# New instruction orders for the mixer phase of a two-phase decoder layer, a float32 mask table, and TensorE transposes for the attention output of the last two tiles

## What was changed

All orders are replaced, LATE now has one for every engine, the sliding-window mask table `am` and two small VectorE copies become float32 tensor-tensor operations (the copies are additions of a zero tile), four transposes on TensorE and a ScalarE copy (piece I) replace the transposing DMA of the attention output for tiles 6 and 7, `w_out` is loaded after the key transposes of tile 0, two norm-weight loads move, and in the MLP phase the squares of the next tile's norm are issued half a subtile earlier.

```diff
@@ -45,20 +45,20 @@
 
 FIRST = {
     "pe": """
-T-4 T-3 T-2 T-1 f0 f1 T0 v0 v1 v2 q0 q1 f2 f3 v3 j0 j1 j2 q2 T1 ak q3 g0 g1 g2 T2 T3 j3 g3 av
+T-4 T-3 T-2 T-1 f0 f1 v0 v1 v2 v3 f2 T0 j0 f3 j1 T1 j2 ak q0 j3 q1 g0 g1 g2 g3 T2 T3 q2 q3 av
 """,
     "act": """
-n-4 n-3 T-4 n-2 n-1 T-3 T-2 T-1 n0 f0 f1 v0 v1 v2 n1 e0 e1 f2 f3 n2 v3 j0 j1 e2 fx j2 T0 n3 ak e3 T1
-g0 g1 g2 T2 j3 g3 T3
+n-4 n-3 n-2 n-1 T-4 T-3 T-2 T-1 f0 f1 v0 n0 v1 n1 v2 e0 v3 f2 e1 j0 f3 j1 T0 j2 e2 n2 ak j3 n3 e3 g0
+g1 g2 T1 T2 g3 fx T3
 """,
     "dve": """
-c-4 c-3 c-2 c-1 c0 b0 b1 c1 q0 q1 b2 b3 fx q2 q3 c2 c3 av
+c-4 c-3 c-2 c-1 b0 b1 c0 c1 b2 b3 q0 q1 c2 fx c3 q2 q3 av
 """,
     "pool": """
-L0 L1 L8 L9 L6 L7 L4 L5 b0 b1 L10 L2 L3 O0 b2 O1 O2 b3 O3
+L0 L1 L8 L9 L6 L7 L4 L5 L10 L2 b0 b1 b2 b3 L3 O0 O1 O2 O3
 """,
     "sp": """
-l-6 l-5 l-4 l-3 l-2 l-1 l0 k0 w4 l1 k1 k2 k3 w5 l2 l3
+l-6 l-5 l-4 l-3 l-2 l-1 l0 l1 k0 k1 k2 k3 l2 l3 w4 w5
 """,
 }
 
@@ -66,53 +66,69 @@
 
 PERIOD = {
     "pe": """
-a00 s0 yp0 yp1 u0 a01 f0 f1 o0 v0 p0 u1 r0 v1 v2 a10 s1 f2 a11 u2 o1 q0 r1 q1 y00 p1 u3 s2 f3 a20
-y01 v3 a21 o2 y10 q2 p2 y11 a30 r2 q3 j0 j1 a31 ak y20 s3 j2 o3 y21 r3 j3 p3 g0 g1 g2 av g3
+s0 a00 f0 u0 s1 o0 a01 f1 v0 s2 a10 yp0 v1 r0 u1 yp1 f2 p0 v2 s3 q0 u2 a11 o1 v3 a20 f3 r1 p1 y00
+y01 q1 a21 q2 a30 y10 y11 p2 o2 j0 a31 r2 ak j1 j2 o3 q3 r3 u3 p3 j3 g0 g1 g2 av g3 y20 y21
 """,
     "act": """
-a00 s0 a01 f0 f1 o0 v0 r0 v1 e0 a10 s1 v2 f2 o1 a11 r1 e1 s2 n0 a20 f3 v3 o2 a21 e2 r2 a30 e3 n1 j0
-j1 ak s3 a31 n2 fx o3 j2 r3 n3 j3 g0 g1 g2 g3
+s0 a00 f0 a01 f1 v0 o0 a10 r0 e0 v1 f2 s1 v2 a11 o1 e1 a20 v3 f3 r1 n0 a21 s2 a30 e2 n1 o2 e3 r2 j0
+s3 a31 ak j1 o3 j2 n2 r3 n3 j3 g0 g1 g2 g3 fx
 """,
     "dve": """
-s0 yp0 x00 yp1 u0 x01 b0 b1 d0 u1 s1 m0 u2 x10 b2 x11 q0 y00 q1 d1 m1 s2 x20 y01 b3 x21 c0 d2 y10 q2
-y11 m2 q3 x30 c1 s3 x31 fx y20 c2 y21 d3 u3 c3 av m3
+s0 u0 s1 x00 b0 s2 b1 yp0 x01 u1 x10 yp1 m0 d0 b2 x11 s3 q0 x20 d1 b3 y00 m1 y01 q1 u2 x21 x30 c0 q2
+d2 y10 y11 c1 m2 x31 d3 q3 c2 c3 m3 u3 av fx y20 y21
 """,
     "pool": """
-s0 s1 b0 m0 s2 b1 m1 b2 b3 s3 m2 m3
+s0 s1 b0 m0 b1 b2 m1 s2 s3 b3 m2 m3
 """,
     "sp": """
-zp i0 i1 k0 z0 i2 z1 t0 w2 l0 l1 t1 k1 w3 k2 z2 k3 i3 t2 w4 t3 w5 l2 l3
+i0 i1 l0 zp z0 k0 t0 t1 l1 k1 k2 k3 w2 i2 i3 l2 l3 z1 t2 t3 w3 z2 w4 w5
 """,
 }
 
 
 LATE = {
+    "pe": """
+a00 u0 s0 yp0 s1 a01 yp1 s2 o0 a10 f0 u1 p0 f1 r0 a11 v0 v1 a20 I0 q0 q1 p1 s3 f2 u2 a21 o1 v2 y00
+I1 a30 r1 y01 f3 v3 a31 ak p2 o2 j0 r2 j1 y10 y11 p3 j2 I2 o3 u3 q2 r3 I3 y20 y21 g0 g1 j3 q3 av g2
+g3
+""",
+    "act": """
+n0 a00 s0 n1 a01 o0 a10 f0 f1 a11 v0 s1 v1 a20 I0 r0 e0 e1 f2 o1 a21 s2 v2 r1 I1 a30 f3 a31 v3 ak o2
+e2 s3 j0 r2 j1 n2 n3 I2 j2 o3 I3 r3 g0 g1 j3 e3 g2 g3 fx
+""",
+    "dve": """
+s0 u0 yp0 s1 x00 x01 yp1 s2 d0 b0 b1 u1 x10 x11 c0 d1 m0 q0 q1 s3 c1 b2 y00 x20 x21 y01 x30 m1 u2 b3
+d2 x31 m2 y10 fx y11 d3 q2 y20 y21 m3 u3 c2 c3 q3 av
+""",
     "pool": """
-s0 b0 s1 m0 s2 Wg0 b1 Wu0 m1 Wg1 Wu1 b2 b3 Wg2 s3 m2 Wu2 Wg3 m3 Wu3 Wg4 Wu4 Wg5 Wu5 Wg6
+s0 s1 b0 b1 m0 s2 m1 Wg0 Wu0 b2 s3 m2 Wg1 Wu1 b3 Wg2 m3 Wu2 Wg3 Wu3 Wg4 Wu4 Wg5 Wu5 Wg6
+""",
+    "sp": """
+zp l0 k0 l1 t0 t1 w2 k1 z0 t2 w3 z1 l2 t3 z2 k2 w4 k3 l3 w5
 """,
 }
 
 
 LAST = {
     "pe": """
-a00 yp0 yp1 u0 s0 G0 o0 a01 G1 r0 p0 G2 u1 s1 G3 a10 U0 U1 a11 G4 a20 u2 o1 a21 U2 G5 r1 p1 U3 U4 G6
-a30 s2 U5 p2 o2 G7 U6 G8 a31 U7 G9 r2 y00 y01 G10 U8 p3 s3 G11 U9 o3 U10 r3 y10 y11 U11 y20 y21 y30
-y31
+a00 G0 U0 s0 G1 u0 s1 a01 yp0 a10 o0 G2 yp1 G3 a11 U1 G4 r0 p0 u1 U2 p1 G5 a20 u2 s2 G6 o1 a21 U3
+a30 G7 s3 I0 a31 U4 r1 U5 G8 U6 I1 p2 o2 G9 U7 p3 r2 G10 y00 y01 U8 I3 y10 o3 G11 I2 r3 y11 y20 U9
+U10 y21 y30 y31 U11
 """,
     "act": """
-a00 s0 G0 o0 a01 G1 r0 G2 s1 S0 S1 G3 a10 a11 a20 G4 a21 o1 S2 G5 S3 r1 s2 a30 S4 G6 S5 G7 G8 S6 o2
-a31 S7 G9 r2 S8 G10 s3 S9 o3 G11 r3 S10 S11
+G0 a00 s0 G1 a01 S0 a10 G2 S1 o0 G3 a11 r0 s1 G4 S2 S3 G5 a20 G6 a21 s2 o1 a30 S4 I0 G7 S5 r1 a31 G8
+I1 s3 S6 G9 o2 S7 r2 G10 S8 I3 S9 o3 I2 r3 G11 S10 S11
 """,
     "dve": """
-yp0 s0 u0 x00 x01 V0 d0 V1 yp1 u1 K0 V2 m0 s1 K1 x10 x11 x20 V3 x21 K2 d1 K3 V4 m1 s2 V5 K4 x30 K5
-V6 d2 V7 u2 x31 V8 K6 K7 y00 y01 m2 s3 K8 V9 d3 K9 V10 y10 V11 y11 K10 m3 y20 K11 y21 y30 y31
+s0 V0 s1 x00 yp0 V1 x01 u0 K0 x10 yp1 V2 V3 x11 d0 u1 K1 d1 m0 V4 x20 K2 s2 K3 u2 V5 s3 x21 V6 K4 K5
+x30 x31 m1 V7 d2 K6 d3 V8 m2 y00 K7 K8 V9 y01 y10 y11 K9 m3 y20 V10 y21 V11 y30 y31 K10 K11
 """,
     "pool": """
-s0 G0 G1 s1 G2 m0 G3 G4 s2 G5 m1 G6 G7 G8 Wu6 m2 s3 G9 G10 Wg7 Wu7 Wg8 Wu8 G11 m3 Wg9 Wu9 Wg10 Wu10
+s0 G0 G1 G2 G3 s1 m0 s2 G4 G5 G6 G7 m1 s3 Wu6 Wg7 G8 G9 m2 Wu7 Wg8 Wu8 m3 G10 Wg9 Wu9 G11 Wg10 Wu10
 Wd0 Wd1 Wd2 Wd5 Wd11 Wd3 Wd4 Wd6 Wd7 Wd8 Wd9 Wd10
 """,
     "sp": """
-i0 zp i1 z0 w2 w3 i2 i3 z1 z2 z3
+zp z0 w2 w3 z1 z2 z3
 """,
...
-        "h1": ("sc",), "h2": ("kv",), "h3": ("o",), "h7": ("ss",), "a1": ("asc0", "asc1"), "a3": ("pv0", "pv1"), "out": ("ho",),
+        "h1": ("sc",), "h2": ("kv",), "ot": ("otp",), "h3": ("o",), "h7": ("ss",), "a1": ("asc0", "asc1"), "a3": ("pv0", "pv1"), "out": ("ho",),
...
-        "na": ("sqr",), "ut": ("ute",), "final": ("fsq",), "f": ("fA", "fC"), "e": ("kt", "eb"), "fx": ("fx",), "g": ("gsil",), "j": ("aq",), "v": ("vt",),
+        "na": ("sqr",), "ut": ("ute",), "ot": ("ote",), "final": ("fsq",), "f": ("fA", "fC"), "e": ("kt", "eb"), "fx": ("fx",), "g": ("gsil",), "j": ("aq",), "v": ("vt",),
...
-DENSE = ("f", "g", "j", "q", "v", "ak", "av", "out")
+DENSE = ("f", "g", "j", "q", "v", "ak", "av", "out", "ot")
...
@@ -281,15 +297,16 @@
                         add(("final_c", t, s - 1))
                         add(("ost", t, s - 1))
                         if norms:
-                            add(("na",) + norm_key(norms[s]))
-                    elif norms:
-                        norm_c(norms[s])
+                            norm_c(norms[s])
                     if s + 1 < NSUB and nh == 1:
                         add(("hr", t, s + 1))
+                        if norms:
+                            add(("na",) + norm_key(norms[s + 1]))
                     add(("down", t, s, nh, 11, 22))
                     add(("down_ev", t, s, nh))
-                elif nh == 0 and norms:
+                elif norms and nh == 0:
                     norm_c(norms[0])
+                    add(("na",) + norm_key(norms[1]))
             add(("final", t, s))
...
-        + [("cst", 960), ("carry", 192), ("stat", 256), ("cns", 160), ("ones", 256), ("hm", 512), ("ident", 256), ("am", 512), ("ml", 160), ("fe", 64), ("fx", 128), ("den", 32)]
+        + [("cst", 960), ("carry", 192), ("stat", 256), ("cns", 160), ("ones", 256), ("hm", 512), ("ident", 256), ("am", 1024), ("zero", 32), ("ml", 160), ("fe", 64), ("fx", 128), ("den", 32)]
...
-        am = at_place("am", "am", [P, 2, P], BF16)
+        am = at_place("am", "am", [P, 2, P], F32)
+        zero = at_place("zero", "zero", [P, 8], F32)
...
+        def attention_turned(t, s):
+
+            return ev("ote", t, s) if t >= NST - 2 else dma("a5", t, s)
...
+                elif kind == "ot":
+                    t, s = key
+                    line.wait_ge(*ev("oa0", t, s))
+                    line.wait_ge(*ev("oa1", t, s))
+                    bank_wait(piece)
+                    pv = ps[bank[piece][0]][:].bitcast(BF16).rearrange("p (c t) -> p c t", t=P)
+                    for c in range(4):
+                        ins = eng.transpose(out=pv[:, c, :], in_=oatt[s % 2][:, c * P:(c + 1) * P], identity=ident[:])
+                    ins.then_inc(sems["otp"], 1)
                 elif kind == "out":
                     t, s, nh = key
                     line.wait_ge(*ev("mixa", t, s))
-                    line.wait_ge(*dma("a5", t, s))
+                    line.wait_ge(*attention_turned(t, s))
...
+                elif kind == "ot":
+                    t, s = key
+                    line.wait_ge(*ev("otp", t, s))
+                    line.wait_ge(*ev("ho", t - 1, s, 1))
+                    act(out=mixT[:, 4:8, s * P:(s + 1) * P], in_=ps[bank[piece][0]][:].bitcast(BF16).rearrange("p (c t) -> p c t", t=P)[:, 0:4], func=AF.Copy).then_inc(sems["ote"], 1)
...
-                    eng.tensor_copy(out=ml[:, h, 2:10], in_=fC[:, 63::64]).then_inc(sems["md"], 1)
+                    tt(out=ml[:, h, 2:10], in0=fC[:, 63::64], in1=zero[:, 0:8], op=ALU.add).then_inc(sems["md"], 1)
...
-                    eng.tensor_copy(out=vaug[:, 0], in_=vaug[:, 4]).then_inc(sems["vcar"], 1)
+                    tt(out=vaug[:, 0], in0=vaug[:, 4], in1=zero[:, 0:1].unsqueeze(2).to_broadcast([P, 2, 65]), op=ALU.add).then_inc(sems["vcar"], 1)
...
-                        line.wait_ge(*dma("a5", *prev(*prev(t, s))))
+                        before = prev(*prev(t, s))
+                        line.wait_ge(*(ev("otp", *before) if before[0] >= NST - 2 else dma("a5", *before)))
...
                     i = key[0]
+                    line.wait_ge(*dma("kt", 0, 3))
...
-                        line.wait_ge(*dma("a5", NST - 1, 3))
```

(11 more changed lines are left out.)

## What the kernel has to compute

```python
u = rmsnorm(h, norm_mix_w[l])
proj = u @ w_in[l]                                   # 1024 x 2816
f = lb + (1.0 - lb) * jax.nn.sigmoid(hf.astype(jnp.float32))
o_hg = hgrn2_chunkwise(q_hg, k_hg, v_hg, log_f)      # S_t = diag(f_t) S_t-1 + k_t v_t^T
o_hg = (rmsnorm(o_hg, hg_norm_w[l]).reshape(B, S, HG_VAL_WIDTH) * jax.nn.silu(hg.astype(jnp.float32))).astype(h.dtype)
o_att = sliding_window_attention_with_sinks(...)     # own and previous 128-key block, 0/1 band mask
mix = jnp.concatenate([o_hg, o_att], axis=-1)
h = h + mix @ w_out[l]                               # 1024 x 1024
v = rmsnorm(h, norm_ffn_w[l])
gate = causal_depthwise_conv(v @ w_gate[l], conv_w[l], conv_b[l])   # 1024 x 2816
h = h + (jax.nn.silu(gate) * (v @ w_up[l])) @ w_down[l]             # 2816 x 1024
return rmsnorm(h, final_norm_w)
```

## Baseline

| what | value |
|---|---|
| median of 3 runs | 1554.96 us (1551.53 to 1658.79) |
| the profiled execution's own time | 1541.49 us |
| its span, slowest core (7) | 1539.9 us; others 1525.5 to 1539.2 |
| TensorE matmul busy | 1435.7 us (93%) |
| VectorE / ScalarE / GpSimd busy | 874.3 / 659.7 / 442.5 us |
| mean granted TensorE clock | 0.983 to 0.988 |
| chain that ended last | PE 67%, DMA 14%, DVE 8%, issue 6% |
| VectorE copy into `ml`, 128x8 float32 (L886) | 32 times, mean 566 ns |
| VectorE copy into `vaug`, 128x130 bf16 (L907) | 8 times, mean 831 ns |
| TensorE transposes `ps<-ident,ubf` (L581) | 64 times, mean 262 ns |

### One profiled run, no edit

How to read it: one execution, slowest core, us unless ns; L and a number is a source line. 1 busy time by engine, 2 the same in 40 slices (tenths; PEclk the granted TensorE clock), 3 DMA queues, 4 the chain that set the end, 5 groups by cost and what they waited for, 6 DMA issues and landing times.

```text
span 1539.9 us, 25397 instructions; the slowest of 8 cores (1525.5 to 1539.9 us)
## 1 busy us (share of the span) xinstructions
PE 1435.7 (93%) x7826; PEld 667.1 (43%) x7826; DVE 874.3 (57%) x1354; ACT 659.7 (43%) x1198; POOL 442.5 (29%) x837
## 2 busy tenths in 40 slices
PE   3899899998989879799999999999999999999998
PEld 1344454444544334344444444444444444444443
DVE  3376867768676547444654654654654654654652
ACT  4576676666767457222332332332332332332321
POOL 4241422324233334422322322322322322322320
PEclk9899999999999989899999999999999999999999
DMA  9907254371735893995104104104104104104102
GB/s 213 198 27 196 62 162 129 95 186 51 196 92 146 131 228 86 184 163 151 42 1 150 42 1 151 41 1 151 42 1 150 42 1 151 42 1 124 42 1 82
DMA packets 129364, 152.25 MB, mean 99 GB/s; under 512 B 97872, under 2 KB 98000, under 8 KB 129232
## 3 DMA queue, kind: packets, MB, share of 16 engines
q1 hardware_dynamic: 122176, 125.45, 28.8%
q0 software_dynamic: 7056, 25.17, 10.4%
HBM read 119.14 MB, written 33.55 MB: 99 GB/s over the span
## 4 chain that ended last, share of the span: by engine, by line
PE 67%; DMA 14%; DVE 8%; issue 6%; ACT 2%; SPq 1%; POOL 1%; DVEq 0%; ACTq 0%; POOLq 0%
PE ps L705 37%; PE ps L715 11%; PE ps L593 8%; PE ps L694 5%; DMA wd<-w_down 3%; DMA xr<-h_mid 3%; DMA uT<-ubf 2%; DMA mixT<-oatt 2%; DVE R L881 2%; DVE ubf L875 2%; DMA xa<-x 1%; PE ps L675 1%; DVE PT L918 1%; DMA wi<-w_in 1%; PE ps L624 1%
## 5 line engine op out<-in xcount | busy, mean ns | idle before, releaser
L705 PE MATMUL ps<-uT,wg 128*128 128x512 bf16 x1408 | 333.1, 379 | 9.1 <-DMA uT<-ubf 7.3
L705 PE MATMUL ps<-uT,wu 128*128 128x512 bf16 x1408 | 332.7, 379 | 0.0
L715 PE MATMUL ps<-wd,actT 128*128 128x512 bf16 x1408 | 308.4, 380 | 6.1 <-DVE xr L981 3.6
L846 ACT ACTIVATE R<-ps 128x512 f32<-128x512 f32 x176 | 105.2, 598 | 404.3 <-PE ps L705 404.3
L963 DVE SCALAR_TENSOR_TENSOR R<-R,csts,R 128x512 f32<-128x512 f32 x176 | 132.4, 752 | 222.5 <-POOL R L1082 222.5
L593 PE MATMUL ps<-uT,wi 128*128 128x512 bf16 x1024 | 241.0, 386 | 8.1 <-ACT akT L810 6.0
L715 PEld LDWEIGHTS ps<-wd,actT 128*128 128x128 bf16 x1408 | 137.4, 98 | 175.7 <-issue 12.7
L705 PEld LDWEIGHTS ps<-uT,wg 128*128 128x128 bf16 x1408 | 136.8, 98 | 176.6 <-issue 14.8
L705 PEld LDWEIGHTS ps<-uT,wu 128*128 128x128 bf16 x1408 | 137.4, 98 | 165.7 <-issue 1.9
L593 PEld LDWEIGHTS ps<-uT,wi 128*128 128x128 bf16 x1024 | 97.7, 99 | 122.5 <-issue 22.0
L1079 POOL COPY carry<-R 128x2 f32<-128x2 f32 x176 | 37.3, 212 | 390.7 <-ACT R L846 389.3
(11 more groups left out here) (114 smaller groups left out, 1466.3 us busy)
## 6 DMA issues: line engine op xcount, KB each, us to landing
xr<-x SPq DMA_DIRECT2D x34, 512.0 KB, 4.8
h_mid<-xr SPq DMA_DIRECT2D x32, 512.0 KB, 3.5
xa<-h_mid SPq DMA_DIRECT2D x32, 512.0 KB, 4.2
xr<-h_mid SPq DMA_DIRECT2D x32, 512.0 KB, 4.2
out<-xr SPq DMA_DIRECT2D x32, 512.0 KB, 2.9
xa<-x SPq DMA_DIRECT2D x30, 512.0 KB, 5.3
wi<-w_in POOLq DMA_DIRECT2D x11, 512.0 KB, 18.2
wg<-w_gate POOLq DMA_DIRECT2D x11, 512.0 KB, 13.3
```

The costliest lines, as they stand in the source:

```text
L705: ins = mm(ps[bank[piece][0]][:, 0:T], lhsT=wbt[w][:, kc, m * P:(m + 1) * P], rhs=vT[:, kc, :], start=(kc == 0), stop=(kc == KC - 1))
L715: ins = mm(ps[bank[piece][0]][:, 0:512], lhsT=actT[:, c, s * P:(s + 1) * P], rhs=wbt[w][:, c % 4, :], start=(c == 0), stop=(c == NFC - 1))
L846: act(out=Gb[c % 2][:, 2:T + 2], in_=ps[bank[piece][0]][:], func=AF.Copy).then_inc(sems["gb"], 1)
```

## A guess before measuring

The prediction took TensorE, busy 93% of the span, to set the time, so only its idle time and slow stretches could be won. Gains of 12 + 18 + 4 = 34 us from about 1555 us gave 1522 us, range 1500 to 1550.

## Measured

Change in run time: +2.3%.

The changed kernel takes 1587.64 us at the median of 4 runs (1582.82 to 1590.37), the kernel before 1553.24 us in the same comparison; the ratio is 1.0229 with a 95% interval of 1.0188 to 1.027: slower for certain, by over 2% not quite. The forecast was 1522 us. In the profiled execution (1587.38 us) the slowest core, core 3, spans 1585.7 us, and TensorE is busy for 1449.0 us of it (91%, after 93%), at a mean granted clock of 0.972.

A forecast was written before the change was run, and what follows sets the result against it.

The forecast's parts named there:

- Counting the float32 mask as neither gain nor loss: VectorE's mask multiplication: 425 ns median, up to 1496 ns, should become longer at the median and steadier; no time counted.
- the first term: Six steady periods: other products placed between waits for the divided attention output save 2 us each, 12 us.
- The wait that the prediction named: TensorE waiting for the division of the attention output, 16.9 us over 20 waits, because scores and values share two PSUM banks.
- The copies of eight elements: VectorE copies on a chain that makes keys: now 566 ns, should shrink; no separate gain counted.
- The second term: Tile 6 and the last tile: 18 us from reordered norms and replacing the transposing DMA, with some clock won back.
- The named waits: Tile 6's 11.1 us behind a norm's input load; 13.8 us for the transposing DMA, tile 6 included, 10.4 in the last.
- a cap on the gain: From 606 us on, DMA engines 0.88 busy with MLP weights, limiting what the last mixer tiles can win.
- The third term: The start, where TensorE is busy 60 of 90 us behind weight loads: 4 us gained.
- The way to the other side: Six periods each grow 3 us, late weights hold TensorE 15 us more: 1588 us; slower by over 2% had chance 0.07.

## Looking back

### Why the prediction was wrong

The prediction was 1522 us, a gain of 34 us out of three terms: 12 us from six steady periods, 18 us from the last two mixer tiles, 4 us from the start. The kernel became 34 us slower. The main cause of the measured outcome is three costs that the change brings along, each shown by an edit that takes it away alone. First, next-tile and final norms share two scratch buffers in the MLP phase: with a scratch of their own for the final norms the ratio to before fell from 1.0229 to 1.0024, about 32 us, of which about 7 us is time that the kernel before lost too; with the MLP order put back it fell to 1.0147, about 13 us. Second, eight weight loads are issued together with the last transposes: held until the transposes had landed, they gave a ratio of 1.0104, about 19 us. Third, the mask is float32: in bf16 the ratio was 1.0117, about 17 us. Each of these sizes carries the scatter of two comparisons, some 7 us either way, and the changed kernel itself was timed in the first comparison only. With a bf16 mask, the loads held and the MLP order put back, all at once, the ratio is 0.981 (0.9766 to 0.9853). Taking away one cost alone never made the kernel faster than before.

That the remaining gain of 1.9% is close to the 2% forecast is chance, since its parts are not those of the sum. Against the kernel before, the stretches of that last kernel are 14.3 us shorter at the start (4 counted), 16.9 us in the six periods (12 counted) and 4.6 us in the last two mixer tiles (18 counted), and what follows them, the MLP phase above all, is 15.6 us longer (nothing counted). They sum to 20 us and not to 1.9%, about 29 us, as the traced execution of the kernel before took about 11 us less than that kernel's median.

**The MLP phase was left out of the sum.** By its ratio this is the largest single cost. The prediction had no term for it, although the diff moves the next tile's squares there. ScalarE's squares of next-tile and final norms take two scratch buffers in turn, and the new order shifts the turns, so that ScalarE waits 32.0 us in an MLP tile for transposing DMAs (3.4 us before). The six middle MLP tiles went from 694.5 to 717.0 us, and to 687.9 us with the final squares in a scratch area of their own.

**Counting the float32 mask as neither gain nor loss was the step of the first term that failed.** The first term was 2 us for each of six periods. It was known that the multiplication took 425 ns at the median and up to 1496 ns, and it was expected to become longer at the median and steadier. It became longer (684 ns) but not steadier (up to 2248 ns). Tiles 1 to 5 took 332.5 us before, 335.7 us after, and 321.5 us after with a bf16 mask. So the orders gave 2.2 us a period (11.0 by 5), about the 2 us that were counted, and the mask took 2.8 us back. The wait that the prediction named, for the divided attention output, did go, from 16.9 to 1.2 us over the mixer phase. But VectorE, though busy for only 256 of 335 us in tiles 1 to 5, stands in the path of each period: in tiles 1 to 6, with the float32 mask, TensorE waited 13.6 us for `qtT` and 3.5 us for PT, both made by VectorE, and with bf16 6.5 and 2.4 us.

The table that the Trainium skill gives in "VectorE: DVE Perf Modes", section "The perf-mode tier table (the rule you actually need)", has a two-tensor operation on 2048 elements at 1224 ns in bf16 and 2293 ns in fp32. An estimate from that table is 267 ns more for 512 elements; the trace shows 259 ns more at the median, so it agrees, also for a case in which only the second operand is fp32.

**The copies of eight elements did not shrink by their new form.** The prediction had them at 566 ns on average and expected less from turning them into additions. They average 460 ns, because fewer of them run beside GpSimd: with GpSimd idle the copy took 171 to 175 ns and the addition 167 to 170 ns, beside it up to 1.2 and 1.0 us.

**The second term was right for tile 6 and wrong for the last tile.** It counted 18 us for tile 6 and the last tile, for waits on the attention output's transposing DMA and on a norm's input. The named waits did vanish (`mixT<-oatt` 13.8 us and `sq` 11.1 us), and the period of tile 6 fell from 76.8 to 73.4 us. But the prediction saw the full DMA engines only as a cap on the gain. They turned a gain into a loss: eight loads issued between 534.79 and 541.63 us met the norm and key transposes of 530 to 550 us, TensorE stood for 20.2 and 15.1 us, and its granted clock averaged 0.72 from 534 to 600 us, which means part of that time at the 1.2 GHz level. The last tile's stretch went from 86.5 to 114.7 us, and to 91.1 us with the loads held back. Even without the collision that stretch is not shorter than before, so the gain that the term put there did not come. What the transposes on TensorE are worth by themselves was not tried.

In "DMA: Bandwidth & Descriptors", section "Queues, rings and completion order", the Trainium skill says that each DMA engine takes turns between the queues that have work for it, a packet at a time. The trace agrees: from 545 to 565 us the queue of the weight loads moved 715 packets with 2.63 MB and the queue with the transposes, which also carries the activations, 769 packets with 0.68 MB, about one for one. So the transposes were slowed and not stopped, to a landing time of 26.1 us for the norm's beside the loads against at most 7.0 us with the loads held.

**The third term was too small.** The start won 13.6 us (82.4 to 68.8), where 4 us were counted. The term rested on the order of weight loads behind which TensorE idled; which of the moved loads won it was not tried.

**The way to the other side had the size right and the way wrong.** It put 1588 us on periods that grow by 3 us each and 15 us of waits for late weights. That this meets the measured 1587.64 us is chance: the periods of tiles 1 to 5 grew by 0.6 us each, and waits for MLP weights are 4.4 us in all. The transposes beside the weights were the ones that waited, not the products that need the weights.

### What to carry to other kernels

When a list of instructions is moved, ask for each buffer taken in turn who gets which one afterwards: a scratch output that nobody reads can still make its engine wait for whoever reads the other user's data. Small transfers that the next stage hangs on should be issued before a burst of big loads, or the burst held until they have landed; a mean DMA share doesn't show such a meeting (0.87 over the stretch with the collision, 0.85 over the weak stretch of tile 6 before). An engine that is busy for 57% of the span, as VectorE is here, can still take back a gain of 2 us a period if its operation stands in each period's path, so a change of type is to be tried by itself. And before an operation is rewritten because its mean is high, its fastest cases are worth a look: where they are short, the mean comes from what runs beside it.

### What the runs showed of the hardware

A two-tensor operation of VectorE takes much longer while GpSimd works. Timeline of the changed kernel, VectorE, first beside GpSimd and then with GpSimd idle:

```profile
367.01 5.26 DVE L954 TENSOR_TENSOR PT<-PT,am 128x512 bf16<-128x512 bf16 x4
...
584.72 1.28 DVE L954 TENSOR_TENSOR PT<-PT,am 128x512 bf16<-128x512 bf16 x2
```

And GpSimd in the first of these stretches:

```profile
367.29 1.30 POOL L1102 TENSOR_TENSOR Sp<-Tst,fx 128x512 f32<-128x512 f32 x1 [2.27 <-DVE Tst L981]
368.55 1.49 POOL L1092 TENSOR_TENSOR R<-R,ml 128x512 f32<-128x512 f32 x1
370.18 1.54 POOL L1095 TENSOR_TENSOR R<-R,R 128x512 f32<-128x512 f32 x1
```

Four multiplications take 1.32 us each (5.26 by 4) beside GpSimd and 0.64 us each (1.28 by 2) without it. Over all 126 multiplications of this core, the 47 that met no GpSimd operation took 671 to 692 ns, and all longer ones met one. That holds in both types: with the bf16 mask those without GpSimd took 404 to 426 ns, and the longest beside it 1498 ns. The float32 type therefore did not buy steadiness. The Trainium skill, in "SBUF — State Buffer", section "SBUF: two separate sides", has VectorE and GpSimd take turns for a shared port pair also when the VectorE operation has two SBUF inputs and GpSimd's reads SBUF. The trace agrees: both of these operations have two SBUF inputs.

The copy of 8 float32 elements and the addition of zeros that replaces it show the same, before and after:

```profile
L886 DVE COPY ml<-R x32: 171/632/1208, 28.5 to 511.1; 128x8 f32<-128x8 f32 x32
```

```profile
L922 DVE TENSOR_TENSOR ml<-R,zero x32: 167/169/979, 28.4 to 513.1; 128x8 f32<-128x8 f32 x32
```

The medians, 632 and 169 ns, seem to favour the addition, but the shortest cases are equal. Before, 17 of the 32 copies ran beside a GpSimd operation and took 572 to 1208 ns; after, 13 of the 32 additions did and took 692 to 979 ns. The new orders moved the median across the gap, not the form of the operation. The copy of 130 bf16 elements into `vaug` is the same case: 193 ns alone and 1045 ns beside GpSimd before, and 280 ns as an addition, none of which meets GpSimd.
